# Normalised input chunks of a decoder step: products with a diagonal in place of scaled, transposed tokens

## The edit

The scaled copies of the tokens are gone. DVE writes a diagonal matrix of each tile's reciprocal roots, and a chunk is the matmul of the raw tokens with that diagonal, which transposes and scales in one. The 14 small vector loads stand ahead of the first weight tile, and their transposes ahead of the second token tile's. The raw transposes of the sample tokens, and their copies, come after unit 0; the copies of the second tile are shared out between ACT and DVE, among the first two chunks. Three chunks are made ahead instead of four, and a unit's chunk comes before the next is made.

```diff
-        xn = arena[:, top[0] + KD * T:top[0] + KD * T + 3 * D].rearrange("p (t d) -> p t d", t=3)
+        x_sq = arena[:, top[0] + KD * T:top[0] + KD * T + 3 * D].rearrange("p (t d) -> p t d", t=3)
+        diag = arena[:, top[0] + KD * T + 3 * D:top[0] + KD * T + 3 * D + TP].rearrange("p (t d) -> p t d", t=3)
...
-            return q if tt == 1 else 4 + q
+            return (1, 2, 3, 6)[q] if tt == 1 else 4 + q
...
-            return 2 + k % 6
+            return (4, 5, 7, 2, 3, 6)[k % 6]
...  (SyncE)
+            vectors()
             weight(0)
-            vectors()
             weight(1)
...  (TensorE)
-            for tt, (t0, n) in enumerate(TILES):
-                pe.wait_ge(x_in[min(tt, 1)], 32)
-                if tt == 2:
-                    pe.wait_ge(xt_cp, 8)
+            def raw(tt):
+
+                t0, n = TILES[tt]
                 for q in range(4):
                     for a in range(4):
                         k = 4 * q + a
...
+            pe.wait_ge(x_in[0], 32)
+            raw(0)
             pe.wait_ge(vecs_in, 16 * 14)
+            pe.wait_ge(xt_cp, 4)
...
+            pe.wait_ge(x_in[1], 32)
+            raw(1)
...
+                if k == 2:
+                    pe.wait_ge(pre_cp, 2)
+                if k == 3:
+                    pe.wait_ge(xt_cp, 8)
                 if k >= 6:
                     pe.wait_ge(in_split, k - 5)
-                elif k == 2:
-                    pe.wait_ge(xt_cp, 12)
                 for tt, (t0, n) in enumerate(TILES):
-                    last = nc.tensor.transpose(bank(scaled_bank(k))[:, t0:t0 + n], xn[0:n, tt, P * k:P * (k + 1)],
-                                               ident[0:n, 0:n])
+                    last = mm(bank(scaled_bank(k))[:, t0:t0 + n], xtok[0:n, tt, P * k:P * (k + 1)], diag[0:n, tt, 0:n],
+                              start=True, stop=True)
...
-            AHEAD = 4
+            AHEAD = 3
             for k in range(AHEAD):
                 scaled(k)
             for k in range(KD):
+                unit(0, range(k, k + 1))
                 if k + AHEAD < KD:
                     scaled(k + AHEAD)
-                unit(0, range(k, k + 1))
-            pe.wait_ge(pre_cp, 2)
+            pe.wait_ge(in_split, KD)
+            raw(2)
...  (ScalarE)
-            raw_copy(0)
+            raw_copy(0, range(2))
             x_root(0)
+            raw_copy(0, range(2, 4))
             act.wait_ge(x_in[1], 32)
-            nc.scalar.activation(xn[:, 1, :], xtok[:, 1, :], ACT.Square, accum_out=x_sums[:, 1:2]).then_inc(sq_ready, 1)
-            x_scale(0)
+            nc.scalar.activation(x_sq[:, 1, :], xtok[:, 1, :], ACT.Square, accum_out=x_sums[:, 1:2]).then_inc(sq_ready, 1)
             x_root(1)
-            x_scale(1)
-            raw_copy(2)
             x_root(2)
...  (ScalarE, behind the high part of chunk k)
+                if k < 2:
+                    raw_copy(1, range(k, k + 1))
+            raw_copy(2, range(4))
...  (VectorE)
-            def x_inverse(tt):
+            def x_diagonal(tt, counted):
+
                 n = rows(tt)
                 dve.wait_ge(rstd_ready, tt + 1)
                 v.reciprocal(x_rstds[0:n, tt:tt + 1], x_roots[0:n, tt:tt + 1]).then_inc(var_ready, 1)
+                dve.wait_ge(var_ready, counted)
+                v.tensor_scalar(diag[0:n, tt, 0:n], ident[0:n, 0:n], x_rstds[0:n, tt:tt + 1], None, ALU.mult
+                                ).then_inc(h_ready, 1)
...
-            x_inverse(0)
-            for q in range(4):
-                dve.wait_ge(xt_mm, 4 + q + 1)
-                v.tensor_copy(x0[:, 4 * q:4 * q + 4, P:2 * P], bank(raw_bank(1, q)).rearrange("p (k t) -> p k t", k=4)
-                              ).then_inc(xt_cp, 1)
+            x_diagonal(0, 3)
+            dve.wait_ge(pre_t, 2)
+            link(v.tensor_copy(vec[:], bank(7)[:, 0:NV]))
...
             x_square(2)
             x_variance(1, 3)
-            x_inverse(1)
             x_variance(2, 3)
-            x_inverse(2)
-            dve.wait_ge(var_ready, 7)
-            v.tensor_scalar(xn[0:NS, 2, :], xtok[0:NS, 2, :], x_rstds[0:NS, 2:3], None, ALU.mult).then_inc(h_ready, 1)
...
+            x_diagonal(1, 6)
+            x_diagonal(2, 7)
...  (VectorE, behind the low part of chunk k)
+                if k < 2:
+                    q = 2 + k
+                    dve.wait_ge(xt_mm, 4 + q + 1)
+                    v.tensor_copy(x0[:, 4 * q:4 * q + 4, P:2 * P], bank(raw_bank(1, q)).rearrange("p (k t) -> p k t", k=4)
+                                  ).then_inc(xt_cp, 1)
```

More of the change, by code:

```diff
@@ L1580, in _ @@
                         k = 4 * q + a
-                        last = nc.tensor.transpose(bank(raw_bank(tt, q))[:, n * a:n * (a + 1)], xtok[0:n, tt, P * k:P * (k + 1)],
-                                                   ident[0:n, 0:n])
+                        last = nc.tensor.transpose(bank(raw_bank(tt, q))[:, n * a:n * (a + 1)],
+                                                   xtok[0:n, tt, P * k:P * (k + 1)], ident[0:n, 0:n])
                     last.then_inc(xt_mm, 1)
+            pe.wait_ge(x_in[0], 32)
+            raw(0)
             pe.wait_ge(vecs_in, 16 * 14)
-            nc.tensor.transpose(bank(1)[:, 0:NV], vec_raw[0:NV, :], ident[0:NV, 0:NV]).then_inc(pre_t, 1)
+            pe.wait_ge(xt_cp, 4)
+            nc.tensor.transpose(bank(7)[:, 0:NV], vec_raw[0:NV, :], ident[0:NV, 0:NV])
             for c in range(CR):
-                last = nc.tensor.transpose(bank(1)[:, P + 32 * c:P + 32 * c + 32], st_raw[0:32, P * c:P * (c + 1)],
+                last = nc.tensor.transpose(bank(7)[:, P + 32 * c:P + 32 * c + 32], st_raw[0:32, P * c:P * (c + 1)],
                                            ident[0:32, 0:32])
-            last.then_inc(pre_t, 1)
+            last.then_inc(pre_t, 2)
+            pe.wait_ge(x_in[1], 32)
+            raw(1)
             opened = set()
@@ L1892, in root, with raw_copy @@
                 nc.scalar.activation(rstd[:], rstd[:], ACT.Sqrt).then_inc(rstd_ready, 1)
-            def raw_copy(tt):
+            def raw_copy(tt, qs):
                 t0, n = TILES[tt]
-                for q in range(4):
+                for q in qs:
                     act.wait_ge(xt_mm, 4 * tt + q + 1)
@@ L1903, in x_root @@
             def x_root(tt):
-                act.wait_ge(var_ready, 2 * tt + 2)
+                act.wait_ge(var_ready, (2, 4, 5)[tt])
                 nc.scalar.activation(x_roots[0:rows(tt), tt:tt + 1], x_roots[0:rows(tt), tt:tt + 1], ACT.Sqrt
                                      ).then_inc(rstd_ready, 1)
[L1909 to L1912, removed]
             act.wait_ge(var_ready, 1)
             nc.scalar.activation(m8[:, 0:1], m8[:, 0:1], ACT.Sqrt)
-            raw_copy(0)
+            raw_copy(0, range(2))
             x_root(0)
+            raw_copy(0, range(2, 4))
             act.wait_ge(x_in[1], 32)
-            nc.scalar.activation(xn[:, 1, :], xtok[:, 1, :], ACT.Square, accum_out=x_sums[:, 1:2]).then_inc(sq_ready, 1)
-            x_scale(0)
+            nc.scalar.activation(x_sq[:, 1, :], xtok[:, 1, :], ACT.Square, accum_out=x_sums[:, 1:2]).then_inc(sq_ready, 1)
             x_root(1)
-            x_scale(1)
-            raw_copy(2)
             x_root(2)
@@ L2156, in x_square @@
                 dve.wait_ge(x_in[min(tt, 1)], 32)
-                v.scalar_tensor_tensor(out=xn[0:n, tt, :], in0=xtok[0:n, tt, :], scalar=1.0, in1=xtok[0:n, tt, :],
+                v.scalar_tensor_tensor(out=x_sq[0:n, tt, :], in0=xtok[0:n, tt, :], scalar=1.0, in1=xtok[0:n, tt, :],
                                        op0=ALU.mult, op1=ALU.mult, accum_out=x_sums[0:n, tt:tt + 1]
@@ L2175, in _ @@
             x_variance(0, 1)
-            x_inverse(0)
-            for q in range(4):
-                dve.wait_ge(xt_mm, 4 + q + 1)
-                v.tensor_copy(x0[:, 4 * q:4 * q + 4, P:2 * P], bank(raw_bank(1, q)).rearrange("p (k t) -> p k t", k=4)
-                              ).then_inc(xt_cp, 1)
+            x_diagonal(0, 3)
+            dve.wait_ge(pre_t, 2)
+            link(v.tensor_copy(vec[:], bank(7)[:, 0:NV]))
+            v.tensor_scalar(spt[:, 0, :], vec[:, V_LAM:V_LAM + CR], -1.0, None, ALU.mult).then_inc(lam_dve, 1)
+            v.tensor_copy(stT[:], bank(7)[:, P:P + 256].rearrange("p (c s) -> p c s", c=CR)).then_inc(pre_cp, 2)
             x_square(2)
             x_variance(1, 3)
-            x_inverse(1)
             x_variance(2, 3)
-            x_inverse(2)
-            dve.wait_ge(var_ready, 7)
-            v.tensor_scalar(xn[0:NS, 2, :], xtok[0:NS, 2, :], x_rstds[0:NS, 2:3], None, ALU.mult).then_inc(h_ready, 1)
[L2188 to L2191, removed]
+            x_diagonal(1, 6)
+            x_diagonal(2, 7)
             def page_row_numbers():
```

## The computation

```python
def _rmsnorm(x, g):
    xf = x.astype(jnp.float32)
    y = xf * lax.rsqrt(jnp.mean(xf * xf, axis=-1, keepdims=True) + EPS)
    return (y * g.astype(jnp.float32)).astype(x.dtype)

def _layer(x, p, pos, conv_prev, h_prev, attend, ln1, w_in, ...):
    h = _rmsnorm(x, ln1)
    xr, gr, q, k, v, qi, ki, wi, gm_r, gm_a = jnp.split(h @ w_in, offs, axis=-1)
    ...
    x = x + mixed @ w_out
    x = x + _hier_moe(_rmsnorm(x, ln2), w_rg, b_rg, w_re, b_re, w1, w3, w2)
    x = x + jax.nn.sigmoid(_rmsnorm(x, ln3) @ w_ple_gate) * (p @ w_ple_proj)
```

## The kernel as it stood

| what | value |
|---|---|
| median of 3 runs | 1892.11 us (1886.69 to 1892.8) |
| profiled execution: own time, span | 1884.58 us, 1882.8 us |
| busy share PE, PEld, DVE, ACT, POOL | 93%, 79%, 61%, 47%, 6% |
| chain that ended last, by engine | PE 81%, DVE 11%, ACT 3%, DMA 3%, issue 2% |
| share of the chain, L1655 (the units' matmuls) | 22% |
| granted TensorE clock, 18 to 48 us, 51 to 60 us | 0.50, 1.00 |

### One profiled run, no edit

One profiled execution on the slowest core, in us unless ns is written; L12 is line 12 of the kernel. 1 busy time (PEld: TensorE's weight loads), 2 busy tenths in 40 slices (PEclk: granted clock), 3 DMA queues, 4 the chain that ended last, 5 costly groups with the idle time before them and its releaser, 6 DMA issues.

```text
span 1882.8 us, 23167 instructions
## 1 busy us (share of the span) xinstructions
PE 1753.9 (93%) x9618; PEld 1496.4 (79%) x9618; DVE 1141.8 (61%) x1349; ACT 880.9 (47%) x979; POOL 119.3 (6%) x75
## 2 busy tenths in 40 slices
PE   7999889756999999999999899999999999996998
PEld 5998768645877877898799887888888788773998
DVE  4786646887871222232344477887887888884433
ACT  4443355444443434431133456775665666663332
POOL 0001003331420000000000000000000000000000
PEclk6999899887999999999999899999999999997999
DMA  7444433321553636456464578998998999994440
GB/s 229 126 123 123 126 92 90 90 67 67 149 151 98 204 103 187 126 156 251 137 163 134 160 265 285 366 367 295 341 341 288 342 337 348 342 306 130 114 118 29
DMA packets 386056, 365.51 MB, mean 194 GB/s; under 512 B 18404, under 2 KB 361620, under 8 KB 383832
## 3 DMA queue, kind: packets, MB, share of 16 engines
q1 hardware_dynamic: 381848, 345.07, 58.5%
q0 software_dynamic: 4096, 18.88, 2.8%
HBM read 353.19 MB, written 10.72 MB: 193 GB/s over the span
## 4 chain that ended last, share of the span: by engine, by line
PE 81%; DVE 11%; ACT 3%; DMA 3%; issue 2%; SPq 0%; POOL 0%; DVEq 0%; ACTq 0%
PE psum L1655 22%; PE psum L805 19%; PE psum L818 9%; PE psum L1642 7%; PE psum L880 6%; PE psum L767 2%; PE psum L1827 2%; PE psum L788 2%; PE psum L1849 2%; DMA arena<-in_w_br_attn 1%; PE psum L1824 1%; PE psum L873 1%; DVE weights_low L2247 1%; DVE arena L2397 1%; ACT weights_high L1939 1%
## 5 line engine op out<-in xcount | busy, mean ns | idle before, releaser
L1068 DVE TENSOR_TENSOR weights_low<-arena,weights_high 128x2048 fp32r<-128x2048 f32 x192 | 439.3, 2292 | 96.8 <-ACT weights_high L923 96.6
L1655 PE MATMUL psum<-input_high,weights_high 128*128 128x320 f32 x1264 | 407.9, 323 | 38.6 <-ACT arena L2004 24.9
L923 ACT ACTIVATE weights_high<-arena 128x2048 fp32r<-128x2048 f32 x192 | 367.5, 1915 | 107.2 <-PE psum L818 57.2
L1655 PE MATMUL psum<-input_low,weights_high 128*128 128x320 f32 x1264 | 396.1, 313 | 0.0
L1655 PE MATMUL psum<-input_high,weights_low 128*128 128x320 f32 x1264 | 395.5, 313 | 0.0
L1655 PEld LDWEIGHTS psum<-input_high,weights_high 128*128 128x128 f32 x1264 | 242.5, 192 | 53.9 <-ACT arena L2004 30.2
L1655 PEld LDWEIGHTS psum<-input_low,weights_high 128*128 128x128 f32 x1264 | 243.2, 192 | 1.0
L1655 PEld LDWEIGHTS psum<-input_high,weights_low 128*128 128x128 f32 x1264 | 242.7, 192 | 0.1
L2247 DVE TENSOR_TENSOR weights_low<-arena,weights_high 128x1024 fp32r<-128x1024 f32 x128 | 150.8, 1220 | 104.7 <-ACT weights_high L1939 104.6
L805 PE MATMUL psum<-weights_high,gathered_high 128*128 128x512 f32 x512 | 212.8, 416 | 1.3 <-DVE weights_low L1068 1.3
L1939 ACT ACTIVATE weights_high<-arena 128x1024 fp32r<-128x1024 f32 x162 | 162.0, 1050 | 95.0 <-PE psum L1655 59.8
(11 more groups left out here) (342 smaller groups left out, 2299.3 us busy)
## 6 DMA issues: line engine op xcount, KB each, us to landing
arena<-in_w SPq DMA_DIRECT2D x384, 512.0 KB, 5.6
arena<-in_w_in SPq DMA_DIRECT2D x64, 1024.0 KB, 5.5
arena<-in_w_out SPq DMA_DIRECT2D x16, 1024.0 KB, 5.9
arena<-in_w_ple_gate SPq DMA_DIRECT2D x16, 1024.0 KB, 7.2
arena<-in_w_br_rnn SPq DMA_DIRECT2D x8, 1024.0 KB, 5.3
arena<-in_w_br_attn SPq DMA_DIRECT2D x8, 1024.0 KB, 5.3
branch_spill<-arena SPq DMA_DIRECT2D x14, 320.0 KB, 6.5
arena<-branch_spill SPq DMA_DIRECT2D x1, 4480.0 KB, 16.6
```

What stands on the lines that cost most here:

```text
L923: nc.scalar.activation(stage[m % STG][0][:], mslots[m % MRING], ACT.Identity).then_inc(s["high"], 1)
L1068: v.tensor_tensor(lo[:], mslots[m % MRING], hi[:].bitcast(F32), ALU.subtract).then_inc(s["split"], 1)
L1655: last = mm(acc[0:m, 0:T], x[:, P * k:P * k + m], y[:], start=(k == 0 and n == 0), stop=(k == KD - 1 and n == 2))
```

## Expected

TensorE was taken as the bound behind the input's preparation. Unit 0 ending 12 us earlier, part given back by late work, put unit 2 at about 54 us against 59.80 us: 5 us less, predicted 1887 us, range 1880 to 1896 us.

## On the chip

Run time stayed within half a per cent, up by 0.46%.

The changed kernel takes 1898.68 us (median of 20 runs, 1891.0 to 1902.3), the kernel before 1889.2 us (20 runs, 1883.9 to 1893.29): a ratio of 1.0046, 95% interval 1.0036 to 1.0056. It is slower by 9.5 us, where 5 us less was forecast.

The account below looks back on a forecast made before the run.

Parts of the forecast that it names:

- 5 us less: Whole kernel: forecast gain, from unit 2 starting at about 54 us against 59.80 us; predicted time 1887 us.
- The late sample tokens, split and spill give time back: Behind unit 0: sample tokens' transposes and copies about 2 us, then the split, then spill and third weight tile 11 us.
- unit 2 starts some 15 us after unit 0's end: Between units 0 and 2: the late work puts unit 2's start at about 54 us, against 59.80 us before.
- idle TensorE may lose a little clock: TensorE, in the wait between unit 0's end and unit 2: a possible small loss of clock, no size given.
- Unit 0 ends at 39 us, not 51.7 us: End of unit 0: about 39 us instead of 51.7 us, a gain of 12 us, part of it given back.
- The first chunk of unit 0 starts at 21.5 us: Kernel start: diagonals stand at about 18.3 us, first projection chunk starts at 21.5 us, not 28.0 us.
- Full clock from about 25 us, since the products are matmuls: TensorE in unit 0: clock rises once the stream is matmuls alone, expected from about 25 us.
- the other side: Rival in unit 0: clock stays 0.50, 2.4 us a chunk, unit 2 at 71 us, 1903 us; slower given 0.13.
- 1.1 us a chunk at full clock, 0.6 us of it products: Unit 0's chunks: 1.1 us each at full clock; diagonal products about 0.6 us with overhead, matmuls 0.44 us.
- The products cost more than the transposes at the same clock, and less scaling pays for it: Start and unit 0: products about 0.6 us a chunk, dearer than transposes; two 2 us scalings and DVE's last leave the chain.
- A start that is earlier ends the kernel earlier: Whole kernel: TensorE stays the bound behind the input's preparation, so a later unit starting earlier should end the kernel earlier.

## Review

### Why the prediction was wrong

The main cause of the loss: the change put the sample tokens' transposes and copies behind unit 0, and two things that unit 1 and unit 2 wait for stand behind them in program order, the split of the second weight tile on ACT, and, on the queue, the 2.6 MB spill with the third weight tile behind it. TensorE, which had gone from unit 0 through unit 2 without a wait, stood still for 2.8 us (4.0 us less 1.1 us of transposes) and for 3.6 us, and the unit behind each gap took 1.8 us longer (8.8 us, not 7.04 us), some 3 us of it at half clock. With the transposes and copies moved back among the chunks and all else of the change left in, the kernel took 1888.91 us (ratio to the kernel before 0.9996, 0.9977 to 1.0015), where the changed kernel takes 1898.68 us. With the late spill alone put into the kernel before, it took 1893.69 us against 1889.01 us (ratio 1.002, 1.0004 to 1.0036). With the sample tokens left behind unit 0, but the third tile ahead of the spill and the split ahead of the copies, it took 1885.97 us (0.9995, 0.9974 to 1.0016).

Point by point:

- *The late sample tokens, split and spill give time back; unit 2 starts some 15 us after unit 0's end.* Right as a mechanism, and a little low: 17.5 us (50.04 to 67.52 us), against 8.1 us before. In it, "idle TensorE may lose a little clock" was 3.6 us, 1.8 us in each of two units.
- *Unit 0 ends at 39 us, not 51.7 us.* This is the step that failed: it ended at 50.04 us. The prediction set 6.9 us given back (15 less the 8.1 of before) against 12.7 us of gain; there were 9.4 us against 1.6 us. Of the 13.5 us by which unit 2 missed its forecast start (67.52 us, not 54 us), 11.0 us are this step and 2.5 us the one above. The clock, a chunk's price and the start, below, are its terms. The kernel with the third weight tile ahead of the spill, whose TensorE program is that of the changed kernel, was traced in an execution that had full clock from its first product at 19.7 us, earlier than forecast, and there unit 0 ended at 44.7 us. So between these two executions the late clock was 5.3 us of the 11.0 us; the other 5.7 us stay at full clock, and lie in the price and the start.
- *The first chunk of unit 0 starts at 21.5 us.* It started at 25.33 us, 2.7 us earlier than before, not 6.5 us. The diagonals stood at 19.9 us and not at 18.3 us, because the vectors' landing at 14.1 us had come onto the chain (nor had two scalings stood on the chain of before, only one, of 1.98 us at 18.67 us: the other ran at 14.15 us, off the chain); and the chunk stood behind three chunks' products, 5.37 us at half clock. With the vectors moved off the chain the first product came 2.3 us earlier, and the time was the same (1889.02 us against 1888.91 us).
- *Full clock from about 25 us, since the products are matmuls.* It came at about 34 us in the traced execution. Until then a chunk took 2.57 us (1.10 + 1.47), near the 2.4 us that the prediction named for the other side. That price was about right and the time for which it holds was not.
- *1.1 us a chunk at full clock, 0.6 us of it products.* Measured: 1.44 us, 0.81 us of products and 0.64 us of the unit's three matmuls. The 0.54 us for 320 columns came from a wide float32 matmul of the rotary step and the 0.44 us from a long run of wide ones; here six narrow products, with six weight loads (0.97 us from 36.94 us), alternate with three wide matmuls (three loads of 0.19 us). What of the difference is the loads, and what the alternation, was not taken apart.
- *The products cost more than the transposes at the same clock, and less scaling pays for it.* Right: at a clock of 0.50 they took 1.47 us a chunk, where the transposes took 0.72 us, and alone in the kernel before they gave 1891.98 us (ratio 1.0008, 0.9992 to 1.0025): neither a gain nor the loss of 9.5 us.
- *A start that is earlier ends the kernel earlier.* It fits where it is a matter of nearly 10 us: with the shift of 9.5 us at unit 2 taken back to 0.4 us, the loss was gone from the time. It is not so for 1 to 4 us: with the second tile split among the chunks unit 2 started 1.2 us earlier, and with the vectors off the chain 3.6 us earlier, and the times stayed (1889.99 us and 1889.02 us against 1888.91 us).

The forecast of 5 us less was thus the difference of two large terms, and the larger one was worked out from an early clock that no row of the trace had shown for such a stream, and from prices of wide matmuls.

The early clock was read from the trace of before; its windows, beside the one of the earlier trace rows (columns as there):

```profile
18.00:24.00 6.00, 2.06 (x12) 1.41 (x12) 2.44 (x9) 5.26 (x9) 0.00 (x0) 0.50 1.10 361
24.00:30.00 6.00, 6.00 (x21) 3.62 (x21) 4.78 (x8) 2.77 (x6) 0.00 (x0) 0.50 1.10 373
30.00:36.00 6.00, 6.00 (x21) 4.53 (x22) 1.76 (x4) 1.98 (x4) 0.00 (x0) 0.50 1.00 350
36.00:42.00 6.00, 6.00 (x22) 4.36 (x20) 2.09 (x4) 1.58 (x3) 0.00 (x0) 0.50 0.22 53
...
50.00:51.00 1.00, 1.00 (x6) 1.00 (x6) 1.00 (x2) 0.49 (x1) 0.00 (x0) 0.61 0.00 0
51.00:52.00 1.00, 1.00 (x9) 1.00 (x8) 0.94 (x1) 0.28 (x1) 0.00 (x0) 1.00 0.00 0
...
54.00:60.00 6.00, 6.00 (x40) 5.68 (x39) 2.08 (x3) 1.33 (x3) 0.00 (x0) 1.00 1.04 289
```

The clock is 0.50 from 18 to 48 us, with transposes between the matmuls up to 48.03 us, and 1.00 from 51 us on. That the transposes kept it low was the author's estimate from such rows, and was not shown. Another trace does not agree: in the kernel with the third weight tile ahead of the spill, TensorE ran nothing but transposes from 13.9 to 19.0 us, and the clock stood at 0.50 from 14 to 19 us and at 1.00 from 20 us, so that the first 18 products took 3.08 us, where they took 5.37 us in the changed kernel. Nor does it follow that matmuls in place of transposes raise the clock soon: in the changed kernel it stayed at 0.50 for 14 us of them.

### What to carry to other kernels

Before work is moved out of a prologue, list what stands behind it in program order on every engine and every DMA queue: here 1.1 us of transposes and their copies held back a weight split and a tile's load, and cost 9.5 us. A load that the next stage needs goes ahead of a large store that nobody waits for (4.9 us less here, by the medians). Take the price of a narrow product among other matmuls from a row of the same shape and order, not from long runs of wide ones (0.81 us here, where 0.6 us was forecast), and count an early full clock only as a chance (it came at about 20 us in one execution of the same TensorE program and at about 34 us in another).

### What was not expected of the hardware

A stream of matmuls alone did not raise TensorE's clock at once. In the changed kernel it began at 19.95 us and the clock rose at about 34 us (0.50 from 33 to 34 us, 1.00 from 35 us); with the products alone in the kernel before it began at 20.39 us, and the chunks came down to full-speed durations at about 41 us (a clock of 0.50 from 38 to 40 us, 1.00 from 41 us); in the kernel with the third tile ahead of the spill, whose program on TensorE is that of the changed kernel, the rise came at about 20 us, with the first product and right behind a stretch of transposes alone. With four filling matmuls ahead of the products, the same start held the clock at 1.00 from 12 us on in one execution and lost it at 24 us in another. What decides it was not settled. The fall is plainer: it came 1 us into unit 1 and 1 us into unit 2 of the changed kernel, behind the gaps of 2.8 us and 3.6 us, and the units took 8.8 us, 1.8 us more than the 7.04 us at full clock; with the third tile ahead of the spill it came within a gap of 2.8 us, at 47 us, and the unit took 9.60 us, 2.6 us more.
